# Spreading the first products of the computed experts between the value quads of a PEER block

### Which function is being tuned?

```python
def peer_ffn(t, w_q, sub_keys, u_tab, v_tab):
    ...
    q = (tf @ w_q).reshape(T, PEER_HEADS, 2, PEER_HALF)
    s = jnp.einsum('thpd,hpnd->thpn', q, sub_keys)
    sv, si = lax.top_k(s, PEER_TOPK)
    ...
    top_s, pos = lax.top_k(cand_s, PEER_TOPK)
    idx = jnp.take_along_axis(cand_i, pos, axis=-1)
    g = jax.nn.softmax(top_s, axis=-1)
    ...
        u = u_tab[ic]
        act = jax.nn.gelu(jnp.einsum('cd,chkd->chk', xc, u))
        w = (gc * act)
        return jnp.einsum('chk,chkd->cd', w, v_tab[ic])
```

### What does the change do?

Eleven first products remain ahead of quad 0; fourteen follow in twos behind quads 0 to 6, seven more one by one behind quads 7 to 13. The quads begin behind gather 44 of `peer_u`, and there is one for every four gathers. The transposition of the second half of `hT` (`second_h`) stands behind quad 14 and goes to `hT` itself; the second value set takes slots in `mixer` and `first` in place of `hT`. The later stages move to other quads, and the second products go at 2.5 pairs per quad. The third set of value slots is used from quad 52 on, in place of 58.

```diff
-EARLY = 5 * TOPK
-TAIL_QUAD = 58
+EARLY = 36
+FIRST_QUAD = 44
+TAIL_QUAD = 52
 def quad_after(k):
-    return EARLY + 3 * k
+    return FIRST_QUAD + 4 * k
+UP_SLOTS = (5, 6, 8, 0, 1, 2, 3, 4, 7, 8, 1, 7, 8, 1, 7, 8, 1, 8, 1, 8, 1, 8, 1, 8) + 8 * (1,)
 def d_slot(n):
-    if n < 3:
-        return 5 + n
-    return (n - 3) % 5 if n < DENSE else 1 + n % 2
+    return UP_SLOTS[n] if n < DENSE else (1, 9)[n % 2]
+def ups_of(k):
+    n = UPS_FIRST + 2 * k
+    if n < 25:
+        return range(n, n + 2)
+    n = 25 + k - 7
+    return range(n, n + 1) if n < DENSE else range(0)
+def downs_of(k):
+    a, b = (max(0, min(2 * DENSE, (m - DOWN_QUAD) * 5 // 2)) for m in (k, k + 1))
+    return range(a, b)
...
-INDEX_UP = {19: 0, 26: 1}
-WEIGHT_UP = 29
-MAP_QUADS = (6, 16)
-GATE_QUAD = 9
-GAIN_QUAD = 25
-DOWN_QUAD = 26
+UPS_FIRST = 11
+INDEX_UP = {1: 1}
+WEIGHT_UP = 7
+SECOND_H_QUAD = 14
+MAP_QUADS = (15, 23)
+GATE_QUAD = 16
+GAIN_QUAD = 32
+DOWN_QUAD = 33
...
-HOT_DOTS = tuple(106 + 3 * b for b in range(GB))
-LAST_JOIN_DOT = 155
-DOWN_DOTS = tuple(quad_after(DOWN_QUAD + 8 * j + 7) + 4 for j in range(3))
-INDEX_OUT = {54 + 12 * w: w for w in range(HEADS)}
-INDEX_IN = {66 + 12 * w: w for w in range(HEADS)}
+HOT_DOTS = tuple(107 + 4 * b for b in range(GB))
+LAST_JOIN_DOT = 172
+DOWN_DOTS = (204, 228, 255)
+INDEX_OUT = {max(8, 10 + 16 * w): w for w in range(HEADS)}
+INDEX_IN = {(24 if w == 0 else 20 + 16 * w): w for w in range(HEADS - 1)}
...
-        h_token = [silu_row[:, :], first[:, 0:D]]
+        h_token = [silu_row[:, :], halves_of(hT[:, :, :])[0]]
...
-        v_rows = [keys_sb[:, :], mixer[:, DENSE * TOK:DENSE * TOK + D], w_ring[:, 2, :], w_ring[:, 3, :]] \
-            + halves_of(hT[:, :, :]) + halves_of(mixedT[:, :, :]) + u_rows[0:4]
+        v_rows = [keys_sb[:, :], w_ring[:, 1, :], w_ring[:, 2, :], w_ring[:, 3, :],
+                  mixer[:, DENSE * TOK:DENSE * TOK + D], first[:, 0:D]] + u_rows[4:6] + u_rows[0:4]
...
                 if k == 0:
-                    pool.wait_ge(s_d_used, DENSE)
+                    pool.wait_ge(s_d_used, 8)
                     pool.wait_ge(s_sps, PH)
                 if k == 1:
-                    pool.wait_ge(s_second, 4)
+                    pool.wait_ge(s_uidx, PH)
                     pool.wait_ge(s_u_used, EARLY)
...
-            for n in range(DENSE):
+            row_index(0)
+            for n in range(UPS_FIRST):
                 up(n)
                 if n in INDEX_UP:
                     row_index(INDEX_UP[n])
...
-            for q in range(4):
-                second_h(q)
             for k in range(QUADS):
                 value_quad(k)
...
+                for n in ups_of(k):
+                    up(n)
+                if k == SECOND_H_QUAD:
+                    for q in range(4):
+                        second_h(q)
...
-                if 0 <= k - DOWN_QUAD < DENSE:
-                    for n in (0, 1):
-                        down_pair(2 * (k - DOWN_QUAD) + n)
+                for n in downs_of(k):
+                    down_pair(n)
```

More of the change, by code:

```diff
@@ L170 @@
 SELECT_DOTS = {7 * w - 5: w for w in range(1, HEADS)}
-UP_EXP = {1: 4, 5: 5, 9: 6, 13: 7, 18: 8, 22: 9, 27: 10, 31: 11}
-UP_GELU = {3: 0, 11: 1, 20: 2, 28: 3}
-HOT_DOTS = tuple(106 + 3 * b for b in range(GB))
-LAST_JOIN_DOT = 155
-DOWN_DOTS = tuple(quad_after(DOWN_QUAD + 8 * j + 7) + 4 for j in range(3))
-INDEX_OUT = {54 + 12 * w: w for w in range(HEADS)}
-INDEX_IN = {66 + 12 * w: w for w in range(HEADS)}
+UP_EXP = {2: 4, 4: 5, 7: 6, 10: 7}
+UP_GELU = {5: 1}
+SELECT_DOTS = {7 * w - 5: w for w in range(1, HEADS)}
+HOT_DOTS = tuple(107 + 4 * b for b in range(GB))
[3 more added lines that the diff above has]
+INDEX_IN = {(24 if w == 0 else 20 + 16 * w): w for w in range(HEADS - 1)}
 NORM_DOTS = {max(8 * w - 2, w + 1): w for w in range(HEADS)}
-WEIGHTS_OUT = {max(18 + 16 * w, 68 + 12 * w): w for w in range(HEADS - 1)}
-WEIGHTS_IN = {max(21 + 16 * w, 78 + 12 * w): w for w in range(HEADS - 1)}
+WEIGHTS_OUT = {24 + 16 * w: w for w in range(HEADS - 1)}
+WEIGHTS_IN = {38 + 16 * w: w for w in range(HEADS - 2)}
 def build(nc, xT, cols, rowv, pos, w_ada, w_qkv, w_chunks, gates, keys, dense, peer_u, peer_v, out):
@@ L216, in build @@
         qS = first[:, 2048:4096].rearrange("p (t q) -> p t q", t=TT)
-        scores_of = [first[:, t * D:(t + 1) * D].rearrange("p (h a n) -> p h a n", h=PH, a=2) for t in range(TT)]
-        h_token = [silu_row[:, :], first[:, 0:D]]
[L219 to L223, removed]
         def halves_of(ap):
@@ L227, in halves_of @@
             return [flat[:, i * D:(i + 1) * D] for i in range(2)]
+        scores_of = [first[:, t * D:(t + 1) * D].rearrange("p (h a n) -> p h a n", h=PH, a=2) for t in range(TT)]
+        h_token = [silu_row[:, :], halves_of(hT[:, :, :])[0]]
+        acc_first = silu_row[:, :]
+        gain = first[:, D:2 * D]
+        x2_second = halves_of(hT[:, :, :])[0]
+        fin_second = w_ring[:, 0, :]
+        h_raw = mixer[:, 7696:7696 + KC * (TOK + 1)].rearrange("p (k t) -> p k t", k=KC)
         arena = mixer[:, 0:DENSE * TOK].rearrange("p (b t) -> p b t", b=DENSE)
         u_rows = [ada_ring[:, i, :] for i in range(4)] + halves_of(mixedT[:, :, :])
-        v_rows = [keys_sb[:, :], mixer[:, DENSE * TOK:DENSE * TOK + D], w_ring[:, 2, :], w_ring[:, 3, :]] \
-            + halves_of(hT[:, :, :]) + halves_of(mixedT[:, :, :]) + u_rows[0:4]
+        v_rows = [keys_sb[:, :], w_ring[:, 1, :], w_ring[:, 2, :], w_ring[:, 3, :],
+                  mixer[:, DENSE * TOK:DENSE * TOK + D], first[:, 0:D]] + u_rows[4:6] + u_rows[0:4]
         d_rows = [mixer[:, DENSE * TOK:DENSE * TOK + D]] + [w_ring[:, i, :] for i in range(4)] \
-            + [mixer[:, i * D:(i + 1) * D] for i in (0, 1, 3)]
+            + [mixer[:, i * D:(i + 1) * D] for i in (0, 1, 2, 3)] + [halves_of(hT[:, :, :])[1]]
         EXTRA = DENSE * TOK + D
@@ L393, in build @@
         s_v = [sem(f"s_v{i}") for i in range(3 * 4)]
-        s_d = [sem(f"s_d{i}") for i in range(8)]
+        s_d = [sem(f"s_d{i}") for i in range(10)]
         s_u_used, s_v_quad, s_acc, s_d_used = sem("s_u_used"), sem("s_v_quad"), sem("s_acc"), sem("s_d_used")
@@ L482, in _ @@
                     sp.wait_ge(s_w_used, 4 * KC - WSLOTS + n - 4 + 1)
+                elif n == 8:
+                    sp.wait_ge(s_sps, PH)
+                elif last_user(d_slot, n) is None:
+                    sp.wait_ge(s_second, 4)
                 else:
@@ L957, in _ @@
                     row_weight(0)
-            for q in range(4):
-                second_h(q)
             for k in range(QUADS):
                 value_quad(k)
-                if (k + 3) % 4 == 0 and (k + 3) // 4 < 13:
+                if (k + 3) % 4 == 0 and (k + 3) // 4 < HEADS - 1:
                     row_weight((k + 3) // 4)
-                if k in (50, 54):
-                    row_weight((k + 2) // 4)
-                if k == TAIL_QUAD:
+                if k == 4 * HEADS - 7:
                     row_weight(HEADS - 1)
@@ L1165, in second_h @@
                 act.wait_ge(s_second, q + 1)
-                if q == 0:
-                    act.wait_ge(s_bests, PH)
                 fn(h_token[1][:, q * 512:(q + 1) * 512], bank[DENSE_BANKS[q % 2]][:, :], ACT.Copy
@@ L1201, in _ @@
                     gate_exp(EARLY_EXP.index(n))
+                if n == 13:
+                    dots_gelu(0)
             score_out(PH - 1)
-            for n in range(DENSE):
+            for n in range(UPS_FIRST):
                 up(n)
@@ L1208, in _ @@
                     dots_gelu(UP_GELU[n])
[L1209 to L1218, removed]
+            for k in range(QUADS):
+                for n in range(quad_after(k) - 4, quad_after(k)):
+                    if n - 2 in SELECT_DOTS and SELECT_DOTS[n - 2] >= PH:
+                        gate_exp(SELECT_DOTS[n - 2])
+                    if n % TOPK == 0 and 2 * TOPK < n <= GATHERS:
+                        dots_gelu(n // TOPK - 1)
+                for n in ups_of(k):
+                    up(n)
+                if k == SECOND_H_QUAD:
+                    for q in range(4):
+                        second_h(q)
+                if k == QUADS // 2 - 1:
+                    for q in range(4):
+                        acc_out(q)
+                if k == GAIN_QUAD:
                     for q in range(4):
                         gain_rows(q)
[L1221 to L1224, removed]
             for q in range(4):
@@ L1727, in _ @@
                     down_out(DOWN_DOTS.index(n))
+            weights_in(HEADS - 2)
+            index_in(HEADS - 1)
             weights_out(HEADS - 1)
```

### What did one profiled run look like?

One profiled execution on the slowest core, in us unless ns is written; L12 is line 12 of the kernel. 1 busy time (PEld: TensorE's weight loads), 2 busy tenths in 40 slices (PEclk: granted clock), 3 DMA queues, 4 the chain that ended last, 5 costly groups with the idle time before them and its releaser, 6 DMA issues.

```text
span 1717.5 us, 18722 instructions
## 1 busy us (share of the span) xinstructions
PE 1334.3 (78%) x6900; PEld 937.9 (55%) x6900; DVE 1195.2 (70%) x2071; ACT 191.7 (11%) x401; POOL 878.8 (51%) x603
## 2 busy tenths in 40 slices
PE   6878997999999999974347676667776667777766
PEld 4437786887888888861013343434443434445532
DVE  7869898876599999997768788864453444434442
ACT  2013664002111111120000000000000000000000
POOL 3401232332244544546678888875555556455652
PEclk8999998999999999996767676788998889889988
DMA  9998887899798889969899999999999999999997
GB/s 380 421 420 312 319 328 296 363 422 364 301 367 344 305 347 386 351 261 393 327 378 372 367 402 386 393 377 407 389 416 403 408 385 408 404 379 405 404 368 307
DMA packets 108084, 633.90 MB, mean 369 GB/s; under 512 B 29130, under 2 KB 29386, under 8 KB 32458
## 3 DMA queue, kind: packets, MB, share of 16 engines
q0 software_dynamic: 73728, 397.69, 58.5%
q1 hardware_dynamic: 34272, 235.09, 34.3%
HBM read 769.84 MB, written 2.10 MB: 449 GB/s over the span
## 4 chain that ended last, share of the span: by engine, by line
DMA 29%; PE 25%; DVE 17%; POOL 15%; issue 13%; ACT 1%; POOLq 0%; DVEq 0%; SPq 0%; ACTq 0%
DMA ada_ring<-in_peer_u,lru_sq 21%; PE ps L830 13%; PE ps L626 9%; DVE ada_ring L1257 6%; DMA ada_ring<-in_w_ada 5%; POOL ada_ring L567 5%; DVE ada_ring L1623 3%; POOL w_ring L589 3%; POOL hT L589 2%; POOL mixedT L589 2%; POOL keys_sb L589 2%; DMA ada_ring<-in_peer_v,sqsum 1%; POOL mixer L589 1%; DMA w_ring<-in_w_chunks 1%; PE ps L798 0%
## 5 line engine op out<-in xcount | busy, mean ns | idle before, releaser
L567 POOL DMA_INDIRECT ada_ring<-in_peer_u,lru_sq x230 | 385.0, 1674 | 362.6 <-DVE picks L1623 286.0
L1623 DVE CUSTOM_DVE_ANT_0 ada_ring<-ada_ring,first 128x2048 f32<-128x2048 f32 x128 | 290.1, 2290 | 308.1 <-DMA ada_ring<-in_peer_u,lru_sq 308.1
L927 PE MATMUL ps<-keys_sb,mixer 128*32 128x512 f32 x248 | 158.7, 801 | 158.7 <-DMA w_ring<-in_peer_v,sqsum 158.7
L1623 DVE CUSTOM_DVE_ANT_0 ada_ring<-ada_ring,silu_row 128x2048 f32<-128x2048 f32 x102 | 230.2, 2288 | 62.7 <-DMA ada_ring<-in_peer_u,lru_sq 62.7
L927 PE MATMUL ps<-hT,mixer 128*32 128x512 f32 x496 | 158.8, 799 | 145.3 <-DMA mixedT<-in_peer_v,sqsum 145.3
L1257 DVE CUSTOM_DVE_ANT_0 ada_ring<-ada_ring,silu_row 128x2048 f32<-128x2048 f32 x96 | 226.4, 2369 | 31.6 <-DMA ada_ring<-in_w_ada 30.6
L895 PE MATMUL ps<-mixer,w_ring 128*128 128x256 f32 x1024 | 229.4, 382 | 5.8 <-DVE x2T L1663 5.8
L895 PEld LDWEIGHTS ps<-mixer,w_ring 128*128 128x128 f32 x1024 | 192.0, 190 | 50.4 <-issue 18.0
L626 PE MATMUL ps<-hT,w_ring 128*128 128x256 f32 x960 | 214.8, 384 | 3.2 <-DMA w_ring<-in_w_chunks 2.4
L626 PEld LDWEIGHTS ps<-hT,w_ring 128*128 128x128 f32 x960 | 183.1, 193 | 30.2 <-DMA w_ring<-in_w_chunks 2.8
L927 PEld LDWEIGHTS ps<-hT,mixer 128*32 128x32 f32 x496 | 39.6, 141 | 244.6 <-issue 244.6
(11 more groups left out here) (262 smaller groups left out, 1697.8 us busy)
## 6 DMA issues: line engine op xcount, KB each, us to landing
ada_ring<-in_w_ada SPq DMA_DIRECT2D x96, 1024.0 KB, 9.0
w_ring<-in_dense SPq DMA_DIRECT2D x55, 1024.0 KB, 8.9
w_ring<-in_w_chunks SPq DMA_DIRECT2D x48, 1024.0 KB, 9.4
w_ring<-in_w_qkv SPq DMA_DIRECT2D x16, 640.0 KB, 11.1
mixer<-in_dense SPq DMA_DIRECT2D x9, 1024.0 KB, 9.1
ada_ring<-in_peer_u,lru_sq POOLq DMA_INDIRECT x230, 12.7
x2T<-in_xT SPq DMA_DIRECT2D x1, 2048.0 KB, 8.1
first<-in_gates SPq DMA_DIRECT2D x1, 1024.0 KB, 14.2
```

Source lines behind the costliest of these rows:

```text
L567: g.indirect_dma_start(u_rows[u_slot(n)], None, peer_u, bass.IndirectOffsetOnAxis(ap=u_idx[:, n:n + 1], axis=0), bounds_check=NKEY * NKEY ...
L927: last = mm(bank[ACC_BANKS[q]][g_ * GROUP:(g_ + 1) * GROUP, :], value_w[w % 2][:, at_:at_ + GROUP], v_rows[quad_set(k) * 4 + g_][:, q * 51 ...
L1623: v.tensor_tensor_reduce(u_rows[slot], u_rows[slot], h_token[t], 1.0, 0.0, ALU.mult, ALU.add, dots[t][:, m:m + 1]).then_inc(s_u_used, 1)
```

### How long did it take before?

| | |
|---|---|
| time, median of 3 runs | 1727.78 us (1725.26 to 1732.41) |
| the profiled execution: its own time / its span | 1719.41 us / 1717.5 us |
| TensorE matmul busy | 1334.3 us (78%) |
| VectorE busy | 1195.2 us (70%) |
| GpSimd busy | 878.8 us (51%) |
| ScalarE busy | 191.7 us (11%) |
| bytes by DMA, mean rate | 633.90 MB, 369 GB/s |
| mean granted TensorE clock | 0.883 |

### What did the forecast say?

VectorE was taken to pace the gathers up to about 758 us, the DMA engines to limit afterwards; -27 + 8 + 6 = -13 us, from 1727.8 to 1715 us; predicted 1714 us, between 1692 and 1739 us.

### Did it help?

The edit cost 1.6% of the run time.

The changed kernel takes 1755.85 us (median of 4 runs, 1751.1 to 1759.5) against 1728.1 us: the ratio is 1.0157, 95% interval 1.0124 to 1.019. It is 28 us slower. The profiled execution has a span of 1749.3 us against 1717.5 us, at the same bytes.

What follows compares the result with a forecast made beforehand.

Steps and rivals of the forecast that it cites:

- What bounds the kernel where the change acts: Up to about 758 us VectorE paces the peer_u gathers; afterwards the DMA engines limit at almost all times.
- 27 us of idle transfer time to be won, less 8 us: Quads from gather 44 (about 612 us) fill idle DMA time; some 8 us off for VectorE saturation, GpSimd order, TensorE's stand.
- The gaps counted: Idle DMA shares before the change: 21.6 us from 600 to 760 us, another 6.0 us from 840 to 880 us.
- 6 us given back at the end: Quads 52 to 58: TensorE's 14.3 us per quad against 10.6 us of transfer, exceeding by 26 us at most; 6 charged.
- The four quads said to stand behind the last dot of the kernel before: End of the kernel: four dots per quad leave eleven quads behind the last dot instead of four.
- The stated way to the other side: TensorE limits both ends, 17.8 us per four dots ahead, full 26 us behind: about 1740 us; slower by over 0.5%: 0.20.

### Why was the prediction wrong?

The forecast was 1714 us, 14 us faster; the change made the kernel 28 us slower (1755.85 against 1728.1 us).

**The main cause.** Value quads were given half of GpSimd's gathers while VectorE still had its selections and gate pairs to do; this put off VectorE's work, and with it the second products. By 960 us the two kernels were level in gathers, blocks and bytes. Two losses come behind it. Between 960 and 1240 us the rate fell from 393 to 364 GB/s: 8.2 MB, or some 20 us at 400 GB/s. And behind the last dot TensorE set the pace, not the transfers.

The first loss has two parts. VectorE did 43 us less between 640 and 960 us and the same 42 us later, between 960 and 1240 us, where the issue of gathers limits and is longer beside dots (1.70 us on average in place of 1.57); 2.9 MB of the 8.2 are gathers not made. The other 5.2 MB are blocks of weights of the second products: the joins, tied to dot 172 in place of 155, let these begin at quad 33 in place of 26 (at 1266 us in place of 1154), so that up to 1240 us none of their blocks was loaded (5 before). The second loss: the last dot ended at 1631 us, 36 us earlier than before, but eleven quads and 16 pairs stood behind it in place of five quads and no pair, and TensorE worked on them for some 82 us with hardly a pause.

Leaving the second products out of both kernels splits the 28 us: 11.5 us remain, which belong to the spread and the order of the gathers, and 16 us go, which belong to the place of the second products. With 105 of their last matmuls left out of the changed kernel it took 1739.7 us, 10 us less by the ratios and 16 by the medians, which points the same way. That the 11.5 us are the work of VectorE put off is read from the windows; no run shows it by itself.

**What bounds the kernel where the change acts: half right.** It was said that VectorE paces the gathers up to 758 us and the transfers limit nearly everything after it. The first holds (VectorE busy 39 of 40 us). The second holds in the kernel before from 1120 us on: gathers then took 14.0 us to land, and GpSimd had 30 us to spare, waiting for dots. Between 960 and 1120 us GpSimd had no free moment either (135.93 us busy of 160, the rest 0.3 us between gathers), at a DMA share of 0.99, and which of the two set the pace is open. In the changed kernel gathers landed in 8.6 to 8.8 us from 960 to 1240 us, nearly the 8.2 us of its early gap: there the transfers were not the limit.

On this the Trainium skill, page "SBUF — State Buffer", section "SBUF: two separate sides", says that transfers issued by GpSimd need descriptors that its cores write, and that VectorE and GpSimd lock a shared pair of ports against each other. A VectorE operation with two SBUF inputs holds the shared pair, by that section, against a GpSimd operation that reads SBUF. The trace agrees with a lock for these gathers: 2.28 us for an issue beside a dot with two SBUF inputs, 0.99 us with VectorE idle. Which port it is no run here shows.

**27 us of idle transfer time to be won, less 8 us: the step that failed.** The gaps counted were filled: 371 in place of 350 GB/s from 640 to 960 us, 6.7 MB or 17 us. But a new gap opened ahead of them, 228 in place of 338 GB/s from 560 to 640 us, 8.8 MB or 22 us, since TensorE stood 13 us for the second index column, only eleven products ran ahead, and 5 blocks of weights were loaded there instead of 11. (Two other kernels with the same order up to there moved 253 and 272 GB/s, so the gap is 5 to 9 MB.) The 8 us taken off for all such effects were too few; by 960 us nothing was won. Yet nothing was lost by then either, and with 16 products ahead in place of eleven the kernel took 1749.7 us, 6 us less by the medians and 2 us, within the noise, by the ratios. So the early gap ate the gain; it isn't shown to be the cause of the 28 us.

The error of method lies deeper. Idle transfer time was added up as if any bytes put into it shortened the end. It matters which bytes: those of `peer_u` set VectorE going and unlock the joins; those of `peer_v` unlock nothing until the end, and are the work that fills gaps later. The change spent the filler early. This reading fits the windows and is not tested by itself.

**The late second products were not priced.** The prediction told of them only as work at the end. Begun behind quad 33 at 2.5 pairs per quad in the kernel before, with all else as it was, they cost 6 to 8 us (1732.5 us).

**6 us given back at the end: right mechanism, too small.** TensorE's work per quad at the end was reckoned to exceed the transfers by 26 us at most, of which the third slot set and the clock should absorb most. The clock did rise to full (a granted share of 1.00 from 1650 to 1700 us) and a quad fell from 5.35 to 3.57 us; with 2.5 pairs of 3.5 us each it took some 12.4 us, not 14.3. But relief of TensorE there still gave 10 to 16 us. The four quads said to stand behind the last dot of the kernel before are five in its trace.

**The stated way to the other side** was TensorE limiting both ends, 1740 us. The end is so. The start is not: two products and a quad were 14.1 and about 3.6 to 5.3 us, and the transfers were at 0.92 to 1.01 from 640 to 800 us. What the moved VectorE work and the late blocks of weights cost between 960 and 1240 us, some 20 us, was missing, and with it the time lay above 1740 us.

What stays open: no run shows the changed order with the VectorE work kept early, and the two shares are known only to some 6 us each. Two edits meant to mend the changed kernel (joins packed and second products four quads earlier, 1772.2 us; three dots per quad from quad 32, 1771.8 us) took 16 us more each by the medians, with new waits between TensorE and VectorE: 33.8 us in the first, 58.4 us in the second.

### What carries over to other kernels?

These are lessons from one case, and the first rests in part on the reading above. Before filling idle transfer time, ask what each stream unlocks: bytes that release the slowest chain of dependent work go first, bytes that release nothing are to be kept as filler for later gaps. When an engine's busy time falls in a stretch and the total is the same, look for the stretch where it comes back and what limits the kernel there. Where three engines run one interleaved order, moving one list by some positions against the others can cost more in mutual waits than the gap that it closes.

### What did the runs show of the hardware?

The issue of a gather of 128 rows takes GpSimd 0.99 us with VectorE idle and mostly 1.9 to 2.3 us beside a dot of 2.29 us, with 0.3 us between two; over the changed kernel the means are 1.03 us (281 gathers that overlap no dot) and 2.02 us (231 that do). With VectorE busy 130 of 160 us, in the kernel before, GpSimd without a free moment issued 80 gathers in those 160 us.

Taking 32 MB of loads and nearly all second products out of the kernel before gave back 76 us of 1727, near to the 84 us of those bytes at 400 GB/s.
